# A two-pass decoder step on one core: the first weight pass keeps one token tile, the second takes three

## The chip, the cores and the metric

The kernel runs on 1 core of one Trainium2 chip. The metric is device time in microseconds (us) from the start of the program to its end; every figure below is of that core. A profiled execution records each instruction and each DMA packet of it.

## The reference

One layer of a hybrid decoder for 512 prompt tokens and 32 sample tokens (8 sequences of 4, each with 4096 tokens of history in a paged cache). Cut to what matters here:

```python
h = rms_norm(x, norm_g); proj = h @ w_in                  # 1024 -> 6656 columns
o_a = sb_attend(qa, ka, va)                               # stick-breaking attention, 8 heads
st, o_b = retention(qb, kb, vb)                           # 4 heads, state carried from tile to tile
merged = sigmoid(ga_pre) * (o_a @ w_a_up) + sigmoid(gb_pre) * (norm(o_b) * silu(gb)) @ w_b_up
x = x + merged @ w_out
h2 = rms_norm(x, norm_ffn_g)
q = (h2 @ w_q).reshape(T, 8, 2, 128); s = q . sub_keys    # 8 heads, 2 x 128 scores each
top 16 x 16 -> 16 experts per head and token: e, g = softmax(top)
x = x + sum_k (g * gelu(u_tab[e] . h2))_k * v_tab[e]_k    # rows of 4 KB, gathered
x = x + sigmoid(rms_norm(x) @ w_ple_gate) * (p_emb @ w_ple)
```

All of it is in float32. The sample tokens attend to their cache (32 pages of 128 tokens each) besides their own four tokens.

## The kernel before, in words

The prompt's 512 tokens are four tiles of 128 rows, numbered 0 to 3; the 32 sample tokens are a fifth, short tile, `PT`. The work up to the expert scores ("the mixer") has nine stages, in this order: N (norm and transposes), Q (the q, k, v projections of the attention), A (attention), R (projections of the retention, with rotation), T (retention), G (its gate), M (merge, the gated up-projections), O (`w_out`, residual, second norm) and K (expert queries and their scores). All weights, 23 blocks of 512 columns, most of them 2 MB, are streamed from memory through six buffers of 512 KB, once per pass. There are two passes, `GROUPS`: FIRST holds tiles 0, 1 and the sample rows through N to M and takes tiles 0 and 1 on through O and K; SECOND holds tiles 2 and 3, and takes the sample rows (whose merged rows it finds in memory, `sample_merge`) through O and K with them.

One projection of one tile is eight matmuls of 128x512 (`project`, L460); each float32 matmul is two PE records in the trace. For a tile, stages N to O have 144 such matmuls, K has 32.

In the first pass the sample's attention over its cache ("decode") runs beside the stages: 64 units, each with two gathers of key pages and two of value pages (512 KB each, L2497 on POOL), 16 PE transposes of keys (L820), score and value matmuls (L833, L888) and softplus chains on ACT and DVE.

After that come 34 "slots", of the expert layer: eight for each prompt tile (one per head) and two for the sample. In a slot the DVE takes the top 16 for the slot after next (`dve_topk`), PE turns its indices (`pe_turn_index`, L2257), POOL gathers 16 times 128 rows of `peer_u` and 16 times 128 rows of `peer_v`, 512 KB a gather (L2301), into one ring of 16 places, the DVE forms 16 dot products (L2202), and PE sums the weighted v rows (`pe_weigh`, L2290, four chunks a slot). The u rows of the next slot but one go into the places whose v rows PE has used; so no gather can run more than this far ahead.

The second pass is "background" of the slots. Each engine's program is one fixed order, made when the program is built: each stage's code is a generator that yields a due time in slots (`when`), and `Background.until(s)` takes in all steps due by slot `s` before the slot's own next step. Due times come from `STAGE_LENGTH`, weights of the stages, spread over `SPANS`: the second pass has slots 0.1 to 13.9. Nothing is reordered when it runs: an engine that waits for one step holds up all that stands behind it. `two_ago` lets a stage begin only when the stage two before it has ended on the other engines. The last part of the layer, the gates of the tiles ("L", `GATE_SLOT`), stands in slots 29.4 to 35.4.

SP issues the weight loads, input loads and stores in an order written out by hand, with waits between them (`drained`, `load_x`, `load_late_x`, `load_gain`, `load_keys`, `store_late`).

The expert scores of a tile (1 MB) wait in on-chip memory for their slots: `SCORES_AT`. Before the change the second tile's go to `SB_AT`, then out to memory (`second_tile_scores`) and back.

Of the kernel before, what the change touches and what calls it, by code (L numbers as in the profile page):

```python
# [7 lines left out]
F32 = mybir.dt.float32  # L8
# [6 lines left out]
P = 128  # L15
# [121 lines left out]
for items_, late_ in (([0, 1, PT], [0, 1]), ([2, 3], [2, 3, PT])):  # L137
    GROUPS.append(Group(len(GROUPS), items_, late_, list(GROUPS)))
# [21 lines left out]
def memory_of(q):  # L160

    f, b, h = F_AT, KV_AT, HREP_AT
    if q == 0:
# [8 lines left out]
                    SG=f + 7424, M=h + 4096, MTMP=h + 7680, PARTS7=h + 8704, SGA=h,  # L172
                    MT=f + 3328, H2=f + 5376, X=(b + 2048, b + 3072), GAIN=f + 8960, hT2=f + 3328,
                    KEYS=h + 1536, KEYT=f, QROW=f + 2048, QP=XB_AT)
    return dict(hT=f, X0=f + 8280, JUNK0=f + 2048,
                QT=f + 2048, SQ=f + 3072, QG=f + 4096, QK=f + 5120,
                Z=f + 3072, E=f + 6656, oaT=f + 9304,
                QBT=f + 2048, KBT=f + 3072, KB=f + 4096, QR=f + 5120, VB=f + 6144, RC=b, RS=b + 1024,
                SD=f + 5120, QS=f + 5376, KD=f + 5632, JUNK5=f + 5888, OBT=f + 2048, GATE=f + 5120,
                SG=f + 4096, M=f + 6144, MTMP=f + 5120, PARTS7=f + 2048, SGA=b + 3072,  # L180
                MT=f, H2=f + 6144, X=(b, b + 1024, b + 2048), GAIN=f + 9304, hT2=f, PARTS8=f + 2304,
                KEYT=f + 3072, QROW=f + 5120, QP=b)
# [10 lines left out]
def stage_units(g, s):  # L193
# [6 lines left out]
STAGE_LENGTH = {0: dict(N=10, Q=40, A=50, R=60, T=70, G=40, M=85, O=45, K=85),  # L200
                1: dict(N=10, Q=34, A=90, R=50, T=25, G=28, M=85, O=45, K=80)}
SPANS = {0: (-2.0, -1.0), 1: (0.1, 13.9)}


def stage_times():

    out = {}
    for g in GROUPS:
        lo, hi = SPANS[g.no]
        total = sum(STAGE_LENGTH[g.no].values())  # L210
        at = 0.0
        for s, length in STAGE_LENGTH[g.no].items():
            out[g.no, s] = (lo + (hi - lo) * at / total, (hi - lo) * length / total / stage_units(g, s))
            at += length
# [36 lines left out]
def bass_decoder_step(nc, ins, outs, consts):  # L251
# [4 lines left out]
    sd = nc.dram_tensor("second_tile_scores", (P, 2 * PEER_H * NKEY), F32, kind="Internal").ap()  # L256
    ctx = ExitStack()
    with ctx:
# [367 lines left out]
        kd_stored, sd_stored, sd_in = sem("kd_stored"), sem("second_scores_stored"), sem("second_scores_in")  # L626
# [397 lines left out]
        def pe_output(pe, g):  # L1024
# [4 lines left out]
            for i, t in enumerate(g.late):  # L1029
                yield when(q, "O", 0.3 * i)  # L1030
                for k in range(2):
                    turn_tile(pe, a["M"][:, i, k * 512:(k + 1) * 512], rows(t), turned[t, k], 4)
# [1627 lines left out]
```

## Time and profile before

| | |
|---|---|
| time, median of 3 runs (lowest to highest) | 2602.31 us (2590.07 to 2609.47) |
| time of the profiled execution; its span | 2608.34 us; 2606.1 us |
| busy: PE, POOL, DVE, ACT | 1709.9, 1507.8, 1269.2, 505.2 us |
| DMA: bytes, mean rate | 851.97 MB, 327 GB/s |
| gathers of peer rows | 1088, of 512 KB |
| mean granted TensorE clock | 0.817 |

A span is the time from the first to the last instruction. Busy is the union of an engine's recorded instructions; a busy PE can still be a PE at half its clock, which the granted clock tells (1.00 is 2.4 GHz, 0.5 is 1.2 GHz). The stretches used below are: the start, to 138.4 us; the stretch in which the decode runs, to 716.6 us; the end of the first pass, to the first index turn of the slots at 805.9 us; the stretch to the second pass's first transposes at 874.0 us; slots with background, to the first weigh step of slot 13 at 1646.6 us; the rest.

### The profile page before, as it was taken

The page shows a single profiled execution, that of the slowest core. Times are in us where ns is not written, and L with a number is a line of the kernel's source. Part 1 is how long each engine was busy: PE and PEld are TensorE (multiplying, and loading weights), DVE is VectorE, ACT ScalarE, POOL GpSimd, SP SyncE. Part 2 cuts the span into 40 slices and gives each one's busy share as a digit, 9 for nine tenths or more (in the row PEclk, how much of TensorE's full clock was granted, in tenths as well). Part 3 has the DMA queues.
Part 4 walks back from the last instruction along what each step waited for, and adds up shares of the span by engine and source line. Part 5 has one row for each costly group of instructions (what it writes and reads, how often), then busy time and mean ns, then how long its engine had stood idle before and what let it go on. Part 6 is the DMA issues. An engine that isn't in the chain of part 4 may idle for free.

```text
span 2606.1 us, 29446 instructions
## 1 busy us (share of the span) xinstructions
PE 1709.9 (66%) x10884; PEld 800.4 (31%) x10884; DVE 1269.2 (49%) x3203; ACT 505.2 (19%) x1062; POOL 1507.8 (58%) x1428
## 2 busy tenths in 40 slices
PE   6899889899989666776796879423231232326637
PEld 2555655554534334333232324100000000002212
DVE  2321321201215667756547564456757557575561
ACT  1533534433522123101011201000000000001211
POOL 1133443423326466756756665777777777777873
PEclk9999988899999787797998989656565665557778
DMA  6566896766878999899999998999999999999996
GB/s 215 180 211 233 298 345 240 262 215 241 287 251 287 333 370 341 303 384 353 370 383 405 400 370 329 373 343 402 381 383 365 344 378 383 389 357 374 351 405 243
DMA packets 269692, 851.97 MB, mean 327 GB/s; under 512 B 30896, under 2 KB 40400, under 8 KB 268912
## 3 DMA queue, kind: packets, MB, share of 16 engines
q0 software_dynamic: 197376, 715.22, 74.0%
q1 hardware_dynamic: 69776, 127.94, 13.7%
q10 hardware_dynamic: 2400, 6.95, 0.7%
q8 instruction: 88, 1.44, 0.2%
q14 instruction: 52, 0.43, 0.0%
HBM read 832.43 MB, written 17.56 MB: 326 GB/s over the span
## 4 chain that ended last, share of the span: by engine, by line
POOL 27%; PE 15%; DMA 10%; issue 8%; DVE 2%; ACT 1%; POOLq 0%; ACTq 0%; DVEq 0%
POOL arena L2301 26%; DMA arena<-in_peer_v_dram,arena 7%; PE ps L460 6%; PE ps L2290 4%; PE ps L1136 2%; DMA arena<-in_w_in_dram 1%; PE ps L1101 1%; POOL arena L2298 1%; DVE arena L2202 1%; DMA arena<-in_w_out_dram 0%; PE ps L782 0%; DMA arena<-in_peer_w_q_dram 0%; PE ps L780 0%; DMA arena<-in_peer_u_dram,arena 0%; PE ps L1068 0%
## 5 line engine op out<-in xcount | busy, mean ns | idle before, releaser
L2202 DVE CUSTOM_DVE_ANT_0 arena<-arena 128x1024 f32<-128x1024 f32 x544 | 645.6, 1224 | 447.2 <-DMA arena<-in_peer_u_dram,arena 441.2
L2301 POOL DMA_INDIRECT arena<-in_peer_u_dram,arena x544 | 608.1, 1118 | 326.0 <-issue 158.7
L2290 PE MATMUL ps<-arena 128*32 128x512 f32 x2176 | 376.0, 819 | 600.1 <-DMA arena<-in_peer_v_dram,arena 600.1
L2301 POOL DMA_INDIRECT arena<-in_peer_v_dram,arena x544 | 612.8, 1126 | 212.1 <-issue 159.8
L460 PE MATMUL ps<-arena 128*128 128x512 f32 (+1 forms) x1472 | 664.2, 604 | 19.6 <-DMA arena<-in_w_in_dram 9.6
L460 PEld LDWEIGHTS ps<-arena 128*128 128x128 f32 (+1 forms) x1472 | 270.6, 189 | 376.0 <-issue 343.7
L2290 PEld LDWEIGHTS ps<-arena 128*32 128x32 f32 x2176 | 79.1, 133 | 839.2 <-issue 838.4
L2497 POOL DMA_INDIRECT arena<-in_cache_v_dram,arena x128 | 125.2, 978 | 336.9 <-PE ps L888 315.9
L2497 POOL DMA_INDIRECT arena<-in_cache_k_dram,arena x128 | 121.3, 947 | 184.1 <-PE ps L820 145.2
L1321 ACT ACTIVATE arena<-ps 128x512 f32<-128x512 f32 x256 | 140.3, 594 | 283.5 <-PE ps L820 277.9
L820 PE MATMUL ps<-arena 128*128 128x128 f32 x1024 | 147.1, 287 | 33.9 <-ACT arena L1321 18.2
L820 PEld LDWEIGHTS ps<-arena 128*128 128x128 f32 x1024 | 117.3, 146 | 93.8 <-issue 70.3
L2265 ACT ACTIVATE arena<-ps 128x16 int32<-128x16 f32 x34 | 6.2, 182 | 567.9 <-PE ps L2257 567.9
L707 PE MATMUL ps<-arena 128*128 128x128 f32 (+1 forms) x352 | 55.0, 295 | 71.1 <-DVE arena L1677 26.3
L888 PE MATMUL ps<-arena 128*32 128x512 f32 x512 | 79.2, 651 | 6.6 <-DMA arena<-in_cache_v_dram,arena 6.4
L2257 PE MATMUL ps<-arena 128*32 128x8 f32 x1088 | 18.0, 191 | 96.6 <-DVE arena L2193 96.6
L707 PEld LDWEIGHTS ps<-arena 128*128 128x128 f32 (+1 forms) x352 | 42.9, 155 | 109.0 <-issue 42.0
L833 PE MATMUL ps<-arena 128*32 128x128 f32 x2048 | 75.2, 289 | 0.7 <-ACT arena L1321 0.7
L833 PEld LDWEIGHTS ps<-arena 128*32 128x32 f32 x2048 | 56.1, 115 | 15.5 <-issue 12.7
L1849 DVE COPY arena<-ps 128x1 f32<-128x1 f32 x16 | 2.5, 157 | 116.7 <-PE ps L859 116.7
L1136 PE MATMUL ps<-arena 128*128 128x512 f32 x128 | 57.5, 602 | 0.0
L2257 PEld LDWEIGHTS ps<-arena 128*32 128x32 f32 x1088 | 15.3, 132 | 130.1 <-DVE arena L2193 112.3
(223 smaller groups left out, 1712.3 us busy)
## 6 DMA issues: line engine op xcount, KB each, us to landing
arena<-in_w_in_dram SPq DMA_DIRECT2D x104, 512.0 KB, 8.8
arena<-in_peer_w_q_dram SPq DMA_DIRECT2D x32, 512.0 KB, 9.1
arena<-h_for_experts POOLq DMA_DIRECT2D x80, 128.0 KB, 9.7
arena<-in_peer_u_dram,arena POOLq DMA_INDIRECT x544, 8.8
arena<-in_peer_v_dram,arena POOLq DMA_INDIRECT x544, 7.6
arena<-in_w_b_up_dram SPq DMA_DIRECT2D x16, 512.0 KB, 9.1
arena<-in_w_out_dram SPq DMA_DIRECT2D x16, 512.0 KB, 7.4
arena<-in_x_prompt_dram SPq DMA_DIRECT2D x8, 512.0 KB, 6.2
```

Source lines behind the costliest of these rows:

```text
L460: last = pe.matmul(bank[0:rows(t), :], x[:, c, cs], weight(pe, g.no, name, c), start=(c == 0), stop=(c == nd - 1))
L707: last = pe.transpose(bank[:, k * P:k * P + n], src[0:n, k * P:(k + 1) * P], ident[0:n, 0:n])
L820: last = pe.transpose(bank[:, (2 * k + j) * P:(2 * k + j + 1) * P], KP[i % 2][a][:, j, hp * P:(hp + 1) * P], ident)
L833: last = pe.matmul(ps[32 * k:32 * k + 32, 6, r * P:(r + 1) * P].rearrange("p (j i) -> p j i", j=2), Qb[:, p // 2 % 2, hp, :], pages[:, k / ...
L888: last = pe.matmul(ps[32 * k:32 * k + 32, 7, :], AdT[:, r, j, a, :], VP[i % 2][a][:, j, :], start=(m == 0 and r == 0 and k > 0), stop=(m = ...
L1136: last = pe.matmul(bank[0:n, :], XT[:, c, 0:n], WG[k][:, c, :], start=(c == 0), stop=(c == DC - 1))
L1321: freed(act.activation(KPT[:, i % 2, 2 * half:2 * half + 2, 256 * a:256 * a + 256], src, ACT.Copy), use)
L2202: dve.tensor_tensor_reduce(ring[j], ring[j], HREP[:, g, :], 1.0, 0.0, ALU.mult, ALU.add, A16[:, p, 4 * g + a:4 * g + a + 1]).then_inc(u_us ...
L2257: last = pe.matmul(ps[32 * b:32 * b + 32, 5, g * 8:g * 8 + 8], ident[:, 32 * g:32 * g + 32], EG[:, p, :, 4 * b:4 * b + 4], start=True, sto ...
L2290: last = pe.matmul(ps[32 * g:32 * g + 32, V_SUM + n, :], DG[:, p, 4 * g + a, :], ring[4 * a + g][:, n * 512:(n + 1) * 512], start=(first_o ...
L2301: pool.indirect_dma_start(ring[j], None, table, bass.IndirectOffsetOnAxis(ap=IDX[:, i % 3, 4 * g + a:4 * g + a + 1], axis=0)).then_inc(row ...
L2497: pool.indirect_dma_start(dst.rearrange("p j n -> p (j n)"), None, cache, bass.IndirectOffsetOnAxis(ap=KIDX[:, at:at + 1], axis=0)).then_i ...
```

## The change

The first pass holds tile 0 and the sample, the second holds tiles 1, 2 and 3 (and the sample's O and K, as before). What goes with it:

- `SPANS` is now a list of pieces: in the second pass the stages N to O have slots 0.1 to 4.9, K has 4.9 to 9.0, since tile 1's scores are wanted for slot 8. `STAGE_LENGTH` gets new weights.
- On-chip places of the second pass are laid out anew; the rotated q of tile 1 to 3 has two buffers instead of one per tile, the products of the rotation one instead of two, so the rotation waits for PE's transposes two items back and for its own last result.
- Tile 1's scores go straight to their place, piece by piece, when tile 0's have been used. Tile 3's go to a place of the second pass and are copied on chip at slot 13 (`s3_in`). The way of the second tile's scores through memory is gone.
- SP: the second pass's input rows are loaded without the wait for that store; the input rows for the residual (`load_late_x`) and the gain after M has drained; the expert keys after the rows for the experts are stored; the state of the retention is stored before the weights of `gb1` are asked for.

The number of instructions on each engine, of gathers, and of weight loads stays as it is but for a few copies.

```diff
-for items_, late_ in (([0, 1, PT], [0, 1]), ([2, 3], [2, 3, PT])):
+for items_, late_ in (([0, PT], [0]), ([1, 2, 3], [1, 2, 3, PT])):
...
-STAGE_LENGTH = {0: dict(N=10, Q=40, A=50, R=60, T=70, G=40, M=85, O=45, K=85),
-                1: dict(N=10, Q=34, A=90, R=50, T=25, G=28, M=85, O=45, K=80)}
-SPANS = {0: (-2.0, -1.0), 1: (0.1, 13.9)}
+STAGE_LENGTH = {0: dict(N=10, Q=35, A=25, R=45, T=65, G=30, M=65, O=30, K=55),
+                1: dict(N=15, Q=50, A=100, R=75, T=40, G=42, M=125, O=65, K=110)}
+SPANS = {0: [("NQARTGMOK", -2.0, -1.0)], 1: [("NQARTGMO", 0.1, 4.9), ("K", 4.9, 9.0)]}
...
-                if t == 3:
-                    act.wait_ge(soft_put, FIRST_SLOT[1] + 2 * c + 2)
+                if t == 1:
+                    act.wait_ge(soft_put, 2 * c + 2)
...
+                if m and q:
+                    dve.wait_ge(r_rot, 2 * g.n0 + m)
...
+                if c == 0 and m >= 2:
+                    wait_full(dve, turn[m - 2])
...
                 drained(0, "K", "pe", "act")
-                sp.dma_start(sd, mem(SB_AT, 2 * PEER_H * NKEY)).then_inc(sd_stored, 16)
                 sp.wait_ge(kd_stored, 16)
-                sp.wait_ge(sd_stored, 16)
+                sp.wait_ge(xd_stored, 16 * FIRST.ln)
+                sp.wait_ge(h2_stored, 16 * FIRST.ln)
                 g, a = SECOND, AREA[1]
                 load_x(g)
                 load_weights(sp, 1, "gb0", 0)
-                drained(1, "R", "pe", "act", "dve")
-                sp.wait_ge(v_stored, 16 * TILES)
-                load_late_x(g)
...
                 sp.wait_ge(t_state, RH * PT)
                 sp.dma_start(outs["ret_prompt"][0, 0].rearrange("h d e -> d h e"), ST).then_inc(ret_stored, 16)
-                load_weights(sp, 1, "wo1", 0)
-                drained(1, "M", "pe", "dve")
+                sp.dma_start(a["M"][3][0:NS, :], md[0]).then_inc(ms_in, 16)
+                load_weights(sp, 1, "gb1", 0)
+                sp.wait_ge(ret_stored, 16)
+                sp.dma_start(a["SGA"][0:NS, :], md[1]).then_inc(ms_in, 16)
+                load_weights(sp, 1, "wo0", 1)
+                drained(1, "M", "pe", "act", "dve")
+                load_late_x(g)
                 load_gain(g)
-                load_keys(g)
                 load_weights(sp, 1, "wq0")
                 store_late(g)
+                sp.wait_ge(h2_stored, 16 * TILES)
+                wait_full(sp, plan[1, "O"][2][PT, 1])
+                load_keys(g)
                 load_weights(sp, 1, "wq3")
...
-                        if i + 2 == FIRST_SLOT[1] - 1:
-                            act.wait_ge(sd_stored, 16)
-                            act.dma_start(mem(SA_AT, 2 * PEER_H * NKEY), sd).then_inc(sd_in, 16)
+                        if i + 2 == FIRST_SLOT[2] - 1:
+                            act.dma_start(mem(SCORES_AT[3], 2 * PEER_H * NKEY), AREA[1]["S3"]).then_inc(s3_in, 16)
...
-                    if t != PT and i == BLOCKS[BLOCK_OF[i]][1][0] + 2:
+                    if t != PT and i == BLOCKS[BLOCK_OF[i]][1][0] + (2 if t else 6):
```

What moves, on PE, in the merge stage of the second pass. Before, where the merge stands, at slots 7 and 8; L2290 is one chunk of a slot's weigh step, L460 x8 one projection of one tile, L2257 an index turn, L470 and L485 the sample's part:

```order
L2290 MATMUL ps<-arena 32x512 x8
L460 MATMUL ps<-arena 128x512 x8
L2290 MATMUL ps<-arena 32x512 x8
L460 MATMUL ps<-arena 128x512 x16
L2290 MATMUL ps<-arena 32x512 x8
L460 MATMUL ps<-arena 128x512 x8
L2290 MATMUL ps<-arena 32x512 x8
L460 MATMUL ps<-arena 128x512 x16
L2257 MATMUL ps<-arena 32x8 x16
L460 MATMUL ps<-arena 128x512 x12
```

One or two projections stand between two chunks. Now the same stage, at slots 2 and 3 (lines are 12 higher in the later part of the file: L2302 is the weigh step, L2269 the index turn):

```order
L2302 MATMUL ps<-arena 32x512 x8
L460 MATMUL ps<-arena 128x512 x32
L2302 MATMUL ps<-arena 32x512 x8
L460 MATMUL ps<-arena 128x512 x40
L2269 MATMUL ps<-arena 32x8 x16
L460 MATMUL ps<-arena 128x512 x48
L2302 MATMUL ps<-arena 32x512 x8
```

Four to eleven projections stand between two chunks. In all, after the second pass's first transposes, PE has nine projections and some transposes ahead of slot 0's first chunk, and the rest of the stages N to O ahead of slot 4's second chunk.

On PE in the first pass, in the merge, one decode unit before (transposes of keys, L820; scores, L833; values, L888):

```order
L820 MATMUL ps<-arena 128x128 x8
L460 MATMUL ps<-arena 128x512 x8
L820 MATMUL ps<-arena 128x128 x8
L833 MATMUL ps<-arena 32x128 x16
L888 MATMUL ps<-arena 32x512 x4
L871 MATMUL ps<-arena 64x64 x16
L820 MATMUL ps<-arena 128x128 x8
L460 MATMUL ps<-arena 128x512 x8
L820 MATMUL ps<-arena 128x128 x8
L485 MATMUL ps<-arena 32x512
L470 MATMUL ps<-arena 32x512 x8
```

And now (lines 1 higher):

```order
L821 MATMUL ps<-arena 128x128 x16
L460 MATMUL ps<-arena 128x512 x4
L834 MATMUL ps<-arena 32x128 x16
L889 MATMUL ps<-arena 32x512 x4
L872 MATMUL ps<-arena 64x64 x16
L821 MATMUL ps<-arena 128x128 x16
L485 MATMUL ps<-arena 32x512
L834 MATMUL ps<-arena 32x128 x16
L884 MATMUL ps<-arena 32x512
L889 MATMUL ps<-arena 32x512 x4
L821 MATMUL ps<-arena 128x128 x16
```

A projection of a tile stood in each decode unit of the merge; now there are units that have none.

On SP, around the gate's weights in the second pass, before:

```order
L2339 DMA arena<-in_x_prompt_dram 128x1024 x2
L447 DMA arena<-in_w_in_dram 128x2x512 x28
L2347 DMA arena<-in_x_prompt_dram 128x1024 x2
L2347 DMA arena<-in_x_sample_dram 32x1024
L2440 DMA arena<-sample_merge 32x1024
L2441 DMA arena<-sample_merge 32x1024
L447 DMA arena<-in_w_in_dram 128x2x512 x4
L2444 DMA out_ret_prompt_dram<-arena 128x4x256
```

And now:

```order
L2351 DMA arena<-in_x_prompt_dram 128x1024 x3
L447 DMA arena<-in_w_in_dram 128x2x512 x28
L2450 DMA out_ret_prompt_dram<-arena 128x4x256
L2451 DMA arena<-sample_merge 32x1024
L447 DMA arena<-in_w_in_dram 128x2x512 x4
L2454 DMA arena<-sample_merge 32x1024
```

The last four pieces of the two gate blocks (`gb0`, `gb1`) stood ahead of the store of the state; now they stand behind it and its wait for the last state of the retention.

## Rows read from the trace of the kernel before

**Rows 1.** The page: PE, DMA busy tenths; an issue, us to landing.

```profile
PE   6899889899989666776796879423231232326637
...
DMA  6566896766878999899999998999999999999996
...
arena<-in_w_in_dram SPq DMA_DIRECT2D x104, 512.0 KB, 8.8
```

**Rows 2.** Stretches: start:end, length, busy us (records) by engine, clock, DMA share, GB/s.

```profile
0.00:138.40 138.40, 102.50 (x685) 60.25 (x687) 39.80 (x96) 52.79 (x107) 22.34 (x28) 0.98 0.59 195
138.40:716.60 578.20, 535.67 (x4656) 310.98 (x4653) 117.08 (x265) 235.67 (x454) 208.61 (x218) 0.96 0.73 261
716.60:805.90 89.30, 79.14 (x367) 35.13 (x365) 21.93 (x75) 22.26 (x39) 23.49 (x32) 0.94 0.70 231
805.90:874.00 68.10, 45.89 (x229) 25.00 (x229) 34.81 (x92) 16.55 (x38) 39.91 (x32) 0.88 0.97 375
874.00:1646.60 772.60, 590.16 (x2776) 266.35 (x2776) 489.31 (x1233) 119.20 (x257) 492.14 (x441) 0.86 0.95 358
1646.60:2604.00 957.40, 356.51 (x2178) 102.70 (x2178) 566.20 (x1445) 58.72 (x169) 721.27 (x680) 0.65 0.98 367
```

**Rows 3.** Seven slots without background, weigh step (L2290) alone: same columns, PE and PEld.

```profile
1760.50:2073.10 312.60, 83.15 (x448) 17.39 (x448) 0.61 0.99 378
```

**Rows 4.** PE groups, first 806 us: count | busy, mean ns | idle before.

```profile
L460 PE MATMUL ps<-arena 128*128 128x512 f32 x624 | 279.2, 600 | 2.7 <-DMA arena<-in_w_in_dram 2.0 <-DVE arena L1694 0.4 <-DVE arena L1714 0.2
L820 PE MATMUL ps<-arena 128*128 128x128 f32 x1024 | 147.1, 287 | 33.9 <-ACT arena L1321 18.2 <-DMA arena<-in_cache_k_dram,arena 14.3
...
L707 PE MATMUL ps<-arena 128*128 128x128 f32 (+1 forms) x132 | 19.9, 288 | 27.3 <-DVE arena L1677 24.6 <-DVE arena L2052 1.5 <-ACT arena L1551 0.7
...
L780 PE MATMUL ps<-arena 128*128 128x256 f32 (+1 forms) x20 | 6.8, 453 | 0.6 <-DVE arena L1764 0.6
...
L949 PE MATMUL ps<-arena 128*128 128x256 f32 x16 | 5.1, 403 | 0.3 <-ACT arena L1442 0.2
```

**Rows 5.** PE groups, slots with background, 874 to 1646.6 us.

```profile
L460 PE MATMUL ps<-arena 128*128 128x512 f32 (+1 forms) x768 | 349.7, 608 | 15.7 <-DMA arena<-in_w_in_dram 7.6 <-DMA arena<-in_w_out_dram 3.7 <-DVE arena L350 1.8
L2290 PE MATMUL ps<-arena 128*32 128x512 f32 x832 | 124.6, 712 | 108.5 <-DMA arena<-in_peer_v_dram,arena 108.5
L707 PE MATMUL ps<-arena 128*128 128x128 f32 (+1 forms) x160 | 23.8, 285 | 27.5 <-ACT arena L347 20.0 <-DVE arena L2052 3.8 <-DVE arena L1991 2.0
...
L1068 PE MATMUL ps<-arena 128*128 128x128 f32 (+1 forms) x96 | 13.0, 279 | 0.1
...
L2257 PE MATMUL ps<-arena 128*32 128x8 f32 x448 | 6.4, 180 | 10.1 <-DVE arena L2193 10.1
```

**Rows 6.** PE in order of time: start us, length us, line, names, count.

```profile
1377.37 14.00 PE L460 MATMUL ps<-arena 128*128 128x512 f32 x32
1391.30 1.93 PE L2290 MATMUL ps<-arena 128*32 128x512 f32 x16
```

**Rows 7.** Two stretches: end of the decode, and the second pass's merge.

```profile
643.90:716.60 72.70, 69.40 (x625) 39.19 (x625) 14.62 (x29) 35.70 (x61) 26.53 (x29) 1.00 0.82 293
1308.00:1400.00 92.00, 90.70 (x332) 35.52 (x325) 50.78 (x137) 15.83 (x23) 48.69 (x44) 1.00 1.00 388
```

**Rows 8.** DVE in order of time, around the first slot's scores.

```profile
848.90 0.17 DVE L2213 TENSOR_TENSOR arena<-arena 128x16 f32<-128x16 f32 x1
...
858.38 0.18 DVE L2186 SCALAR_TENSOR_TENSOR arena<-arena 128x16 f32<-128x16 f32 x1
```

**Rows 9.** PE's waits, 874 to 1646.6 us: total us, times, longest.

```profile
PE ps L2290 <- DMA arena<-in_peer_v_dram,arena: 108.5, 17, 25.0
PE ps L707 <- ACT arena L347: 20.0, 1, 20.0
PE ps L794 <- ACT arena L1289: 14.8, 4, 6.8
...
PE ps L768 <- issue: 0.2, 1, 0.2
```

More of the change, by code:

```diff
@@ L208, in stage_times @@
     for g in GROUPS:
[L209 to L214, printed above, removed]
+        for names, lo, hi in SPANS[g.no]:
+            total = sum(STAGE_LENGTH[g.no][s] for s in names)
+            at = 0.0
+            for s in names:
+                length = STAGE_LENGTH[g.no][s]
+                out[g.no, s] = (lo + (hi - lo) * at / total, (hi - lo) * length / total / stage_units(g, s))
+                at += length
     for t in GATE_ORDER:
@@ L667, in area @@
                           QBT=(RH, w), KBT=(RH, w), SD=(2, P), QS=(2, P), KD=(2, P), KB=(n, 512), VB=(n, D),
-                          RC=(2, 512), RS=(2, 512), QR=(n, 512), PARTS4=(512,), JUNK5=(RV,), SB=(2, RH, RV),
+                          RC=(2 - q_no, 512), RS=(2 - q_no, 512), QR=(2, 512), PARTS4=(512,), JUNK5=(RV,), SB=(2, RH, RV),
                           QM=(RH, DECB, NS), KM=(2, RH, P), QSs=(RH, NS), SDs=(RH, NS), OBT=(DC, w), GATE=(2, 512),
-                          PARTS6=(512,), SG=(n, 512), SGA=(D,), M=(3, D), MTMP=(2, 512), PARTS7=(512,), MT=(DC, wl), H2=(len(g.late), D),
+                          PARTS6=(512,), SG=(n, 512), SGA=(D,), MTMP=(2, 512), PARTS7=(512,), MT=(DC, wl), S3=(2 * PEER_H * NKEY,),
                           GAIN=(D,), hT2=(DC, wl), PARTS8=(512,), KEYS=(2 * PEER_H, P),
                           KEYT=(2 * PEER_H, P), QROW=(2, 512), QP=(2, 4, P))
-            out = {name: mem(at, *shapes[name]) for name, at in a.items() if name != "X"}
-            return dict(out, X=[mem(at, D) for at in a["X"]])
+            several = ("X", "M", "H2")
+            out = {name: mem(at, *shapes[name]) for name, at in a.items() if name not in several}
+            return dict(out, **{name: [mem(at, D) for at in a[name]] for name in several})
         AREA = [area(g) for g in GROUPS]
@@ L936, in pe_rope @@
                         pe.wait_ge(r_rot, 2 * g.n0 + m + 1)
-                        turn_tile(pe, a[("QR", "KB")[c]][:, g.items.index(t), :], rows(t), turn[m], RH)
+                        turn_tile(pe, a["KB"][:, g.items.index(t), :] if c else a["QR"][:, m % 2, :], rows(t), turn[m], RH)
         def pe_retention(pe, g):
@@ L1031, in pe_output @@
                 for k in range(2):
-                    turn_tile(pe, a["M"][:, i, k * 512:(k + 1) * 512], rows(t), turned[t, k], 4)
+                    turn_tile(pe, a["M"][i][:, k * 512:(k + 1) * 512], rows(t), turned[t, k], 4)
             yield when(q, "O", 1)
@@ L1041, in pe_output @@
                 for k in range(2):
-                    turn_tile(pe, a["H2"][:, i, k * 512:(k + 1) * 512], rows(t), turned2[t, k], 4)
+                    turn_tile(pe, a["H2"][i][:, k * 512:(k + 1) * 512], rows(t), turned2[t, k], 4)
         def pe_queries(pe, g):
@@ L1618, in act_gating @@
             yield when(t, "L", 1.2)
+            act.wait_ge(s3_in, 16)
             if t == PT - 1:
@@ L2025, in dve_merge @@
                     wait_free(dve, pr.use[c - 1, t])
-                    into, sg = a["M"][0:r, i, cs], a["SG"][0:r, i, :]
+                    into, sg = a["M"][i][0:r, cs], a["SG"][0:r, i, :]
                     tmp = into
@@ L2033, in dve_merge @@
                     dve.wait_ge(ms_in, 32)
-                    into, sg = a["M"][0:r, 2, cs], a["SGA"][0:r, cs]
+                    into, sg = a["M"][g.late.index(t)][0:r, cs], a["SGA"][0:r, cs]
                     tmp = sg
@@ L2149, in step @@
                     dve.wait_ge(own_step["dve"][0], n)
-            if BLOCK_OF[i] == 0:
-                wait_free(dve, plan[0, "K"][4][2 * (i // 2)])
-            elif BLOCK_OF[i] == 1 and first_of(i):
-                dve.wait_ge(sd_in, 16)
+            blk = BLOCK_OF[i]
+            if blk < 2:
+                items, scored = plan[blk, "K"][1], plan[blk, "K"][4]
+                wait_free(dve, scored[items.index((i % PEER_H // 2, blk))])
+            elif blk == PT - 1 and first_of(i):
+                dve.wait_ge(s3_in, 16)
             elif first_of(i):
```

50 lines of the change are left out of this document (25 added, 25 removed).

## The prediction

> **What bounds the kernel now.** I read the page's slices first: PE is at 8 to 9 tenths for the first twelve slices, the DMA engines at 9 from the fourteenth almost to the end [rows 1]. So two regimes: first PE, then DMA. The windows cut at the events of the program give them a size [rows 2]. In the stretch with the decode PE is busy 535.7 of 578.2 us, while the DMA engines move 261 GB/s. From 874.0 to 1646.6 us, thirteen slots with the second pass in their background, it is the other way round: DMA share 0.95 at 358 GB/s, PE busy 590.2 of 772.6 us. The reader should see that the slots hide most of the second pass: bare slots, of which seven take 312.6 us, 44.7 us each, at DMA share 0.99 [rows 3], stand against 59.4 us with background (772.6 / 13). A slot moves 32 gathers of 512 KB, 16.8 MB. But this cover is used up in places: in the second pass's merge PE is busy 90.7 of 92.0 us [rows 7]. So each regime has to be asked how much PE work leaves it, and how much room the other still has.
>
> **The change, part by part.** The order shows the same matmuls; what counts is where tile 1 and the slots now stand. The sum goes along the same cuts, for the profiled execution, whose span is 2606.1 us and whose time 2608.3; the median of the runs shown, 2602.3, is 6 us less, and I carry the difference over to it.
>
> *a. To the first index turn (805.9 us before).* PE is busy 102.5 + 535.7 + 79.1 = 717.3 us there, idle 88.6 [rows 2]. Tile 1's stages N to O leave. Its 144 matmuls are 288 records at 279.2 / 624 = 0.447 us: 129 us. Its 48 transposes at 19.9 / 132: 7 us [rows 4]. Its share of attention and retention: the two largest lines of these stages have 6.8 and 5.1 us for tiles 0 and 1 together, six others less than 5.1 each, so 12 to 42 us in all, of which tile 1 has some two thirds; I take 22. Sum 158 us. K gains nothing here: four K projections stand before the second index turn in either order. If PE's idle time stays, this part takes 805.9 - 158 = 648 us, the low end. Against it stands the decode, whose gathers don't get fewer. The stretch moved 261 x 578.2 = 151 MB; some 122 of the 158 us lie in it (not the three Q and two `w_out` projections), so at PE's pace it would take 456 us and need 331 GB/s. The fastest of its pieces that I found moved 293 GB/s [rows 7]. At that rate it takes 515 us, and the part 707 us, the high end. The slots show that 378 GB/s are possible [rows 3], so this end is no wall; but the decode has two buffers for each kind of page, and PE already waited 33.9 us for its transposes of keys, behind ACT and cache gathers [rows 4]. The end of the pass (one tile's merge, output, norm, queries in a row, with nothing of another tile between) also fills worse. I take **690 us**, nearer to the high end for these two reasons.
>
> *b. To the second pass's first transposes (68.1 us before).* Before, PE stood 20 us here for the tiles' rows [rows 9], which came after K's second tile and the store of its scores. Both are gone. What is next late is the DVE: slot 0's dot products end 43.0 us after the index turn, at 848.9, and the top 16 behind them at 858.6 [rows 8]; only then does its order have the norm. That makes 52.7 + 3 us: **56 us**, between 50 and 62.
>
> *c. Stages N to O of three tiles, up to slot 4's first chunk.* This is the term that decides. PE's background in the thirteen slots is 590.2 - 124.6 (weigh) - 6.4 (index) = 459 us [rows 2, 5]. Of it K of two tiles and the sample is 192 records of L460 at 349.7 / 768 = 0.455 (87 us), 48 transposes at 0.149 (7 us) and the scores, 13.0 us [rows 5]: 107 us. So N to O of two tiles and the sample is 352 us, and with tile 1's 158 us it is 510 us. Packed without gaps a record of L460 takes 14.00 / 32 = 0.4375 us [rows 6], 4% less than the mean here, since some of these now run at half clock (the granted clock is 0.86 in these slots [rows 2]). As the new order is dense I take 490 us. To it come four slots' chunks at four times 1.93 us each [rows 6] and index turns, 32 us. PE work: 522 us. For the gathers of four slots alone 4 x 44.7 = 179 us would do: here PE is the bound, and the DMA engines, with some 67 MB of rows and 38 MB of weights, wait. Then PE's own waits. In the thirteen slots they are 108.5 us for v rows, 20.0 for the input rows of part b, and sixteen smaller ones from 14.8 to 0.2 us, together 67 us [rows 9]. The first go: v rows have a third of a long slot to come. The others are of the chains of attention, retention and output; they grow with the third tile and shrink where a chunk's wait hid nothing. One is new: on SP the last four pieces of the gate's weights stand behind the state's store and its wait for the last retention step, so PE meets the gate without them once, for about a weight piece's 8.8 us from issue to landing [rows 1]. The rotation's new waits (one result and two transposes back) cost nothing, as projections of 7 us stand between; and the residual's rows, now behind M on SP, have `w_out`'s first three projections, 21 us, to land in (without these, 9 us more). I take 72 us, between 30 (none but the chains of attention) and 130 (twice those of before). Sum **594 us**, 552 to 652.
>
> On the clock, the rows say that sparse matmuls here lose 4%. The Trainium skill ("TensorE: Matmul & The Clock Gate", section "HAM oscillation — how this bites in real kernels") says that PE falls back to 1.2 GHz in waits for data and that dense matmuls keep it at 2.4. The trace agrees, by those 4%; by the clock of before the term would be 510 + 32 + 72 = 614 us, and this is inside its range.
>
> *d. Slots 4 to 12 (nine).* K's four blocks are spread over slots 4.9 to 9.0, about one projection of 7 us per chunk, some 40 us of PE per slot, below the slot's own time. So DMA is the bound again: 9 x 44.7 = 402 us, and for the other bytes, three blocks of queries' weights (6.3 MB), residual and norm rows stored, keys, scores, one tile's rows for the experts, some 14 MB at 378 GB/s [rows 3], 38 us: **440 us**, 425 to 460. The copy of tile 3's scores on ACT's queue at slot 13 moves 1 MB, as the copy of tile 1's did at slot 5 before, and costs nothing new.
>
> *e. From slot 13 to the end* nothing is changed: **957 us** [rows 2].
>
> Sum: 690 + 56 + 594 + 440 + 957 = 2737, and 2 us after the last cut: a span of 2739 against 2606, 133 us more. Of the median: **2735 us**, 5% slower. In words: part a gives back 116 us and part b 12, and c and d take 1034 us for thirteen slots that took 773.
>
> **The rivals.** *Hidden after all (faster).* PE is idle for 772.6 - 590.2 = 182 us in the thirteen slots, more than tile 1's 158. If this idle time took it, part c and d would stay at 773 us, and the sum 690 + 56 + 773 + 957 + 2 = 2478, of the median 2474. It speaks for it that PE's idle time there is mostly for v rows [rows 9], that is, free for other work. Against it stands where the work is put: the idle time is spread over thirteen slots, the order puts N to O into the first four. It decides from the point at which part c is under 594 - 133 = 461 us, and PE's own work in it, 522 us, is above that. It could only be if the busy time of matmuls were less than it looks, which the 14.00 us for 32 records speaks against. The same is in a rule of the Trainium skill ("Perfetto Trace Analysis", section "Optimization Strategy"): where the most-contended engine changes over time, interleaving the regimes may help. The kernel before does this in 773 us of slots; the change takes regimes apart, and the rule speaks against it with the sign of my sum.
>
> *Part a gains little (slower still).* If the decode keeps its 261 GB/s, the stretch keeps its 578 us, part a takes 648 + 122 = 770 us, and the median's time is 2815. For it: two buffers, and PE's waits for keys. Against: pieces at 293 GB/s with PE 69.4 of 72.7 us busy [rows 7].
>
> *No waits (about the same).* Part a at 648 us, part c at PE's 522 us: 2739 - 42 - 72 = 2625 us of span, 2621 of the median. For it: in the merge PE has 98% [rows 7]. Against: the attention's and retention's chains waited before with fewer tiles.
>
> **How the numbers follow.** My forecast has 0.80: parts a and c within their ranges. No waits 0.09, part a gains little 0.07, hidden after all 0.04. The time is 2735 us. For the range: the low ends of a and c together are 2735 - 42 - 42 = 2651, the high ends 2735 + 17 + 58 = 2810, and both at once are rare; I leave out the two rivals' far ends and give 2645 to 2810. Changes within 1% (2576 to 2628) can hardly be told from none here, as the three runs spread by 0.7%. Faster by more than that is the first rival: 0.04. Within 1% is the third rival for the greater part: 0.07. Slower 0.89.
>
> **What would show it.** After the change: the first index turn at 670 to 707 us, with the decode stretch at 280 to 300 GB/s; the second pass's first transposes some 56 us behind it; from there to slot 4's second chunk some 590 us with PE busy over 85%, granted clock near 1.00, DMA at about 180 to 200 GB/s, and no waits of PE for v rows; then slots of 45 to 55 us. Wrong I would be if slots 0 to 3 took less than 115 us each, or if the first part ended before 640 us.

## The result, and the profile after

The changed kernel takes 2708.0 us (median of 4 runs, 2705.5 to 2721.5), the kernel before 2605.9 us beside it (4 runs, 2590.1 to 2614.6): a ratio of 1.041, 95% interval 1.035 to 1.047. The predicted time was 2735 us, 1% more; of the loss itself, 133 us of span were predicted and 97 came. The profiled execution after has a span of 2703.5 us and a time of 2705.5 us.

The page's slices after, PE and DMA, which answer to [rows 1]:

```profile
PE   5988888988498998999798422322323232225647
...
DMA  7688978888964557657899999999999999999996
```

The DMA engines now have their hole in the twelfth to nineteenth slice, where PE is at 8 or 9, and are at 9 from the twenty-first to the last but one; before they were so from the fourteenth, but for two slices. The windows of after, cut at the events of [rows 2] and at the first weigh step of slot 4 (start, decode, end of the pass, to the second pass's first transposes, to slot 4, to slot 13, the rest):

```profile
0.00:64.20 64.20, 38.14 (x141) 16.11 (x142) 12.92 (x30) 12.82 (x26) 8.30 (x12) 1.00 0.77 262
64.20:600.30 536.10, 475.89 (x4794) 288.33 (x4791) 112.18 (x265) 246.89 (x473) 223.42 (x233) 0.95 0.84 299
600.30:675.20 74.90, 62.67 (x318) 27.86 (x316) 20.45 (x77) 17.32 (x31) 22.29 (x32) 0.95 0.84 283
675.20:723.70 48.50, 12.82 (x118) 7.82 (x117) 33.21 (x85) 10.23 (x26) 35.84 (x32) 0.66 1.03 404
723.70:1302.20 578.50, 533.22 (x2024) 265.24 (x2024) 250.75 (x574) 109.01 (x226) 155.46 (x142) 0.96 0.60 206
1302.20:1745.50 443.30, 241.30 (x1322) 90.03 (x1320) 273.63 (x727) 34.63 (x100) 317.06 (x298) 0.75 1.00 379
1745.50:2701.20 955.70, 357.79 (x2178) 103.20 (x2178) 565.58 (x1448) 58.77 (x169) 732.70 (x681) 0.66 0.97 362
```

The fifth row is the loss: in 578.5 us PE is busy 533.2, and the DMA engines move 206 GB/s, where thirteen slots before moved 358 [rows 2]. What PE waits for in this row (us in total, times, longest; the first entry is the gap between the input transposes themselves and, for 34.7 us, the one ahead of the window's start), then two of its groups:

```profile
PE ps L708 <- DVE arena L1683: 38.0, 3, 34.7
PE ps L795 <- ACT arena L1290: 15.6, 9, 6.0
PE ps L966 <- DVE arena L1952: 6.2, 8, 1.8
PE ps L781 <- DVE arena L1770: 5.9, 3, 3.4
PE ps L460 <- DMA arena<-in_w_in_dram: 4.9, 4, 2.6
```

```profile
L460 PE MATMUL ps<-arena 128*128 128x512 f32 x864 | 382.8, 600 | 8.6 <-DMA arena<-in_w_in_dram 4.9 <-DMA arena<-in_w_out_dram 1.9 <-DVE arena L350 1.0
L2302 PE MATMUL ps<-arena 128*32 128x512 f32 x256 | 31.5, 600 | 0.0
```

The weigh step (L2302) has no idle time here: the 108.5 us for v rows of [rows 5] are gone from these four slots. In the next stretch they are back:

```profile
PE ps L2302 <- DMA arena<-in_peer_v_dram,arena: 155.0, 23, 19.5
```

PE in order of time at the turn of the passes (start us, length us), and the end of the dot products of slot 0 on the DVE:

```profile
687.86 1.13 PE L1069 MATMUL ps<-arena 128*128 128x128 f32 x8 [0.78 <-ACT arena L1583]
723.67 1.94 PE L708 MATMUL ps<-arena 128*128 128x128 f32 x8 [34.68 <-DVE arena L1683]
```

```profile
712.76 0.17 DVE L2225 TENSOR_TENSOR arena<-arena 128x16 f32<-128x16 f32 x1
```

The wait is the one foreseen, for the DVE's top 16 and norm behind slot 0's dot products; these ended 37.6 us after the index turn instead of 43.0 [rows 8]. PE's two largest lines ahead of the first index turn, for [rows 4]:

```profile
L460 PE MATMUL ps<-arena 128*128 128x512 f32 x336 | 157.7, 623 | 4.9 <-ACT arena L1489 1.7 <-DMA arena<-in_peer_w_q_dram 1.3 <-DMA arena<-in_w_in_dram 1.0
L821 PE MATMUL ps<-arena 128*128 128x128 f32 x1024 | 150.7, 290 | 48.7 <-DMA arena<-in_cache_k_dram,arena 29.5 <-ACT arena L1322 17.4
```

### The profile page after: what moved, and what is told of

It reads as the page before. It is cut to its first block, busy times and chain, and to the rows that moved or that the text cites. A ratio compares the mean times of both kernels' runs of the same rounds, so it can differ in the third digit from the quotient of the medians.

```text
span 2703.5 us, 29449 instructions
## 1 busy us (share of the span) xinstructions
PE 1721.8 (64%) x10884; PEld 798.6 (30%) x10884; DVE 1268.9 (47%) x3203; ACT 489.7 (18%) x1048; POOL 1495.1 (55%) x1428
## 4 chain that ended last, share of the span: by engine, by line
POOL 29%; PE 19%; issue 10%; DMA 7%; DVE 2%; ACT 1%; POOLq 0%; ACTq 0%; SPq 0%; DVEq 0%
POOL arena L2313 29%; PE ps L460 11%; DMA arena<-in_peer_v_dram,arena 4%; PE ps L2302 3%; PE ps L1137 2%; DMA arena<-in_w_in_dram 1%; PE ps L1102 1%; DMA arena<-x_after_mixer 1%; POOL arena L2310 1%; DMA out_y_prompt_dram<-arena 1%; DVE arena L2214 1%; PE ps L783 0%; PE ps L708 0%; PE ps L781 0%; DMA arena<-in_w_out_dram 0%
## 5 line engine op out<-in xcount | busy, mean ns | idle before, releaser
L2313 POOL DMA_INDIRECT arena<-in_peer_u_dram,arena x544 | 616.8, 1134 | 399.7 <-PE ps L2302 220.3
L2313 POOL DMA_INDIRECT arena<-in_peer_v_dram,arena x544 | 591.8, 1088 | 379.3 <-DVE arena L2214 219.5
L2302 PE MATMUL ps<-arena 128*32 128x512 f32 x2176 | 386.2, 841 | 649.6 <-DMA arena<-in_peer_v_dram,arena 649.6
L460 PE MATMUL ps<-arena 128*128 128x512 f32 (+1 forms) x1472 | 662.5, 605 | 13.9 <-DMA arena<-in_w_in_dram 5.9
L460 PEld LDWEIGHTS ps<-arena 128*128 128x128 f32 (+1 forms) x1472 | 272.8, 190 | 378.2 <-issue 353.2
L2302 PEld LDWEIGHTS ps<-arena 128*32 128x32 f32 x2176 | 80.8, 136 | 899.5 <-issue 898.0
L2510 POOL DMA_INDIRECT arena<-in_cache_k_dram,arena x128 | 121.9, 952 | 145.6 <-PE ps L821 107.7
L821 PE MATMUL ps<-arena 128*128 128x128 f32 x1024 | 150.7, 290 | 48.7 <-DMA arena<-in_cache_k_dram,arena 29.5
L2269 PE MATMUL ps<-arena 128*32 128x8 f32 x1088 | 18.7, 194 | 115.6 <-DVE arena L2205 115.6
L889 PE MATMUL ps<-arena 128*32 128x512 f32 x512 | 77.4, 646 | 8.5 <-DMA arena<-in_cache_v_dram,arena 8.5
L2289 ACT ACTIVATE arena<-arena 128x16 f32<-128x16 f32 x34 | 7.3, 215 | 330.5 <-DVE arena L2228 330.4
L2046 DVE TENSOR_TENSOR arena<-ps,arena 128x512 f32<-128x512 f32 (+1 forms) x20 | 13.7, 686 | 104.8 <-PE ps L460 82.1
L2269 PEld LDWEIGHTS ps<-arena 128*32 128x32 f32 x1088 | 15.6, 137 | 150.4 <-DVE arena L2205 144.7
```

The lines of the kernel that those rows point to most:

```text
L460: last = pe.matmul(bank[0:rows(t), :], x[:, c, cs], weight(pe, g.no, name, c), start=(c == 0), stop=(c == nd - 1))
L821: last = pe.transpose(bank[:, (2 * k + j) * P:(2 * k + j + 1) * P], KP[i % 2][a][:, j, hp * P:(hp + 1) * P], ident)
L889: last = pe.matmul(ps[32 * k:32 * k + 32, 7, :], AdT[:, r, j, a, :], VP[i % 2][a][:, j, :], start=(m == 0 and r == 0 and k > 0), stop=(m = ...
L2269: last = pe.matmul(ps[32 * b:32 * b + 32, 5, g * 8:g * 8 + 8], ident[:, 32 * g:32 * g + 32], EG[:, p, :, 4 * b:4 * b + 4], start=True, sto ...
L2302: last = pe.matmul(ps[32 * g:32 * g + 32, V_SUM + n, :], DG[:, p, 4 * g + a, :], ring[4 * a + g][:, n * 512:(n + 1) * 512], start=(first_o ...
L2313: pool.indirect_dma_start(ring[j], None, table, bass.IndirectOffsetOnAxis(ap=IDX[:, i % 3, 4 * g + a:4 * g + a + 1], axis=0)).then_inc(row ...
```

## The experiments

Three theories stood at the start. Theory 1, of the prediction: the *place* costs; PE work is free only under slots that have idle PE time, and four slots have too little for three tiles. Theory 2: the *amount* costs; a third tile is more than the slots can hide, wherever it stands. Theory 3: transfers or chains of other engines set the pace of the dense stretch.

A measure for all of them, worked out from the traces: a slot goes from the first chunk of its weigh step to that of the next; its *background* is PE's busy time without weigh steps and index turns; *hidden* is background less what the slot took over a bare slot's 44.7 us [rows 3]. "N..O ends" is the due time, in slots, at which the stages N to O end; "first" is the first chunk of slot 0 in us (cuts at a chunk or an index turn stand 0.2 to 0.3 us ahead of its record, here and in the windows). The names are those of the runs below; "before" and "after" are the two kernels.

```
kernel               N..O ends   first   slots 0-12   background   hidden
before                 (11.4)    905.0      741.6         442        282
b9, two tiles            9.0     916.0      731.5         423        272
b7, two tiles            6.9     916.2      786.4         418        212
b5, two tiles            4.9     922.4      832.4         410        159
after, three tiles       4.9     801.0      944.5         570        206
a3, three tiles          2.9     833.4      959.8         545        166
a53, three tiles         5.3     803.9      963.7         574        191
l19, two tiles          12.4     897.7      695.0         368        254
```

**Two tiles in five slots.** The kernel before with the due times of after for N to O; in this family K stays where it was. (Left out of the diffs here and below: the loop that reads `SPANS` as a list of pieces.)

```diff
-SPANS = {0: (-2.0, -1.0), 1: (0.1, 13.9)}
+SPANS = {0: [("NQARTGMOK", -2.0, -1.0)], 1: [("NQARTGMO", 0.1, 4.9), ("K", 11.43, 13.9)]}
...
```

> The kernel before, two tiles in the second pass; only the due times move: stages N to O of the second pass get slots 0.1 to 4.9 instead of 0.1 to 11.4, K stays at 11.4 to 13.9. No instruction is added or removed. Theory 1 (place: PE work loses its cover where a few slots hold all of it): from the second pass's first transposes to slot 4, PE has 352 us of background and some 35 us of the slots' own, with 45 us of waits as in the changed kernel, 430 us; the nine slots behind it need 440 us (44.7 us each and 38 us for other bytes). 870 us for what took 773, so some 95 us slower, 2700 us. Theory 2 (amount: the third tile is more than the slots can hide, wherever it stands): nothing moves by more than 20 us here, 2590 to 2625 us.

Measured: 2731.5 us against 2608.2, ratio 1.048 (1.046 to 1.050). So no tile moved, and a loss as large as that of the change is there, 123 us. Its windows, from the second pass's first transposes to slot 4 and on to slot 13:

```profile
868.20:1317.50 449.30, 387.86 (x1567) 193.12 (x1568) 211.38 (x496) 81.94 (x160) 154.59 (x139) 0.94 0.72 255
1317.50:1754.80 437.30, 208.88 (x1211) 73.20 (x1209) 277.26 (x732) 30.43 (x91) 317.94 (x301) 0.72 0.98 369
```

449 us were expected to be 430, and 437 to be 440. The thirteen slots hid 282 us before and hide 159 now, 123 us less; some 32 us of their background have moved ahead of slot 0, which begins 17 us later. So the slots take 91 us more and the profiled execution 109 us (a span of 2714.8 for 2606.1); that the medians differ by 123 us too is chance. Theory 2 falls as the cause of a loss of this size.

**Two tiles in seven slots, and in nine.** The same line with 6.9 and with 9.0 for 4.9.

> As the run before it, with N to O of two tiles and the sample in slots 0.1 to 6.9. Theory 1: to slot 6 PE has 352 us of background, 52 us of the slots' own, 45 us of waits, 450 us; the other slots 6.1 times 44.7 and 38 us, 311 us. 761 us for what took 773, so no difference, 2580 to 2615 us: seven slots are about as much cover as two tiles need. Theory 2: no difference either. If it is slower by over 40 us, the cost is not in the cover but in the density itself.

> The kernel before with N to O of the second pass in slots 0.1 to 9.0, K as it was. In five slots the same work cost 123 us, in seven 57 us. If a slot hides a fixed 24 us of PE's background, as in those two (slot lengths less 44.7 us, taken from the background between its chunks): five slots hid 89, seven some 165, nine some 216 of 350 us, and the other slots are bare, so 2 slots more hide 48 us more: 2615 to 2630 us, some 10 us slower than the kernel before.

Measured: seven, 2665.0 us against 2608.2, ratio 1.021 (1.018 to 1.024); nine, 2610.9 against 2604.1, ratio 1.003 (1.001 to 1.006). The first expectation missed: it had no difference, and the run is 57 us slower. A part is its own slip: it counted 6.1 slots from slot 6 on where there are seven, 40 us. The rest is that the stretch to slot 6 took 490 us, not 450: PE waited 77 us in it where 45 were taken, 24.7 us of them for v rows again. The run lies beyond the 40 us at which this expectation would have blamed the density itself; without the slip it would have had 28 us, and what is beyond these is for the most part PE's waits. With hidden time per slot, the second came out near, 7 us slower for some 10 (its range of times began at 2615 us).

**Three tiles in three slots, and in 5.3.** After, with other bounds.

```diff
-SPANS = {... 1: [("NQARTGMO", 0.1, 4.9), ("K", 4.9, 9.0)]}
+SPANS = {... 1: [("NQARTGMO", 0.1, 2.9), ("K", 2.9, 9.0)]}
```

> The changed kernel with N to O of the three tiles in slots 0.1 to 2.9 instead of 0.1 to 4.9, and K in 2.9 to 9.0. Theory 1: PE has the same work ahead of it, less 2 slots' own 8 us, so that this stretch takes 563 us instead of 578, but two slots more stand behind it, at 44.7 us each, less up to 15 us since K is spread wider: 60 to 75 us slower than the changed kernel, 2765 to 2785 us. Theory 3 (transfers of the slots' rows set the pace of the dense stretch): two slots' rows less in it shorten it by as much as the two slots take behind it, so no difference, 2695 to 2720 us.

> The changed kernel with N to O in slots 0.1 to 5.3 instead of 4.9, K in 5.3 to 9.0. By a fixed 24 to 27 us per slot, 0.4 of a slot hides 10 us more; K's shorter stretch may take 5 of it back: 2692 to 2708 us, hardly to be told from the changed kernel. If it gains over 30 us, the end of the dense stretch is a threshold and not a slope.

Measured: three, 2746.7 us, ratio to the kernel before 1.052 (1.048 to 1.055), some 39 us over after; 5.3, 2712.9 us, ratio 1.042 (1.038 to 1.045), no different from after. Less cover costs, as theory 1 has it, but less than expected: two dense slots hid 57 us where four had hidden 108, so that each was worth 25 us and not 37, and K's six slots hid 14 us more than its four. The result lies between the ranges of the two theories, nearer to that of theory 1. More cover by 0.4 slots gave nothing: three of its slots (0, 2, 4) hid only 15, 21 and 12 us.

**Half the rows.** After, with half of each gather in the dense slots.

```diff
+            few = i < 4 if table is v_rows else 1 <= i < 5
+            r = 64 if few else 128
-            pool.indirect_dma_start(ring[j], None, table, ...IDX[:, i % 3, ...
+            pool.indirect_dma_start(ring[j][0:r, :], None, table, ...IDX[0:r, i % 3, ...
```

> The changed kernel, but the gathers of v rows of slots 0 to 3 and of u rows of slots 1 to 4 fetch 64 of 128 rows; the other 64 keep what was in the ring (part of the experts' sums of tile 0 is thus not computed from their rows). Theory 1: PE is the bound in the dense stretch, so it keeps its 578 us within 8 us, at 150 GB/s instead of 206; only slot 4 can gain some us: 2695 to 2712 us. Theory 3: some 33 of the 119 MB go, a quarter of the stretch, and it takes 430 to 500 us: 2550 to 2630 us.

Measured: 2703.0 us, ratio to the kernel before 1.036 (1.033 to 1.039). The dense stretch:

```profile
733.80:1309.50 575.70, 530.45 (x2023) 264.70 (x2024) 252.48 (x579) 110.76 (x230) 142.07 (x142) 0.96 0.52 153
```

575.7 us at 153 GB/s for 578.5 at 206: the slots' gathers had room to spare, and theory 3 falls for them.

**Half the columns.** After, with less PE work and the same transfers.

```diff
+                m = 256 if g.no == 1 and name[:2] != "wq" else 512
-                last = pe.matmul(bank[0:rows(t), :], x[:, c, cs], weight(pe, g.no, name, c), ...
+                last = pe.matmul(bank[0:rows(t), 0:m], x[:, c, cs], weight(pe, g.no, name, c)[:, 0:m], ...
```

> The changed kernel, but each projection of a tile in the second pass's stages Q to O multiplies 256 of the 512 columns of its weights (the other half of each result is left from earlier work); weights and gathers are moved as before. Theory 1 (PE is the bound of the dense stretch): L460 is 383 us there, some 185 us of it go, and the stretch falls from 578 us to 395 to 420 us, when the transfers (119 MB at 379 GB/s, 314 us) still hide behind it: 2520 to 2550 us. Theory 3 (transfers or the chains of the other engines set the pace): the stretch stays over 500 us, and the time over 2620 us.

Measured: 2574.9 us (one run). The dense stretch, and one of PE's waits in it (lines are 1 higher in this run):

```profile
726.50:1172.00 445.50, 365.20 (x2023) 273.64 (x2024) 250.06 (x575) 109.68 (x227) 158.44 (x142) 0.91 0.74 267
```

```profile
PE ps L461 <- DMA arena<-in_w_in_dram: 27.4, 15, 4.4
```

PE's busy time fell by 168 us and the stretch by 133. The sign and most of the size are those of theory 1, though stretch and time lie some 25 us above its ranges. The other 35 us are PE's waits, 80 us in all for 45; 22.5 us of them are waits for these weights (27.4 us, 4.9 in after), which the expectation left out.

**Half the pages.** After, for part a.

```diff
+                    r = 64 if i >= 2 else 128
-                    pool.indirect_dma_start(dst...("p j n -> p (j n)"), None, cache, ...KIDX[:, at:at + 1]...
+                    pool.indirect_dma_start(dst...("p j n -> p (j n)")[0:r, :], None, cache, ...KIDX[0:r, at:at + 1]...
```

> The changed kernel, but from unit 2 on each page gather of the decode fetches 64 of 128 partitions (the rest is left from the unit two before, so the sample's attention is not computed from its own pages). What is asked: does PE or do the page gathers set the pace of part a, 675 us? If PE with short waits: its waits for pages, 29.5 and 8.5 us, go, and the first index turn comes at 630 to 650 us, the time is 2660 to 2685 us. If the gathers set the pace behind other engines' waits too: all of PE's 60 idle us of the decode stretch go, 610 to 625 us, and 2640 to 2655 us. If neither: within 10 us of the changed kernel.

Measured: 2703.1 us (one run), first index turn at 678.2 us (675.2 in after). The decode stretch, and PE's longest wait in it; in after this wait is 29.5 us in 17 pieces:

```profile
64.20:600.30 536.10, 474.62 (x4788) 289.78 (x4786) 112.00 (x265) 247.42 (x473) 213.37 (x234) 0.94 0.72 186
```

```profile
PE ps L821 <- DMA arena<-in_cache_k_dram,arena: 28.2, 14, 4.7
```

186 GB/s instead of 299, and neither the stretch nor the wait moved: the transposes of keys begin between 63.7 and 599.6 us here, in after between 64.4 and 600.1. So the decode's bytes set nothing in part a that this run can tell. What the waits for pages hang on, if not on bytes (the time to issue a gather and have it land, or the moment at which POOL may issue it), was not tried. The page of after has POOL idle ahead of these gathers for the most part behind PE's own use of the pages, which points to the second without showing it:

```profile
L2510 POOL DMA_INDIRECT arena<-in_cache_v_dram,arena x128 | 124.1, 970 | 248.1 <-PE ps L889 226.5
L2510 POOL DMA_INDIRECT arena<-in_cache_k_dram,arena x128 | 121.9, 952 | 145.6 <-PE ps L821 107.7
```

**The opposite of the change.** If a slot hides some 25 us of PE whatever its load, background should stand in more slots, not in fewer. In the kernel before only the scores of tile 3 are wanted late, and those of tile 2 piece by piece from slot 14 on. So K can go on into slots that are bare:

```diff
+            elif BLOCK_OF[i] == 2:
+                items, scored = plan[1, "K"][1], plan[1, "K"][4]
+                wait_free(dve, scored[items.index((i % PEER_H // 2, 2))])
...
-SPANS = {0: (-2.0, -1.0), 1: (0.1, 13.9)}
+SPANS = {0: [("NQARTGMOK", -2.0, -1.0)], 1: [("NQARTGMO", 0.1, 12.4), ("K", 12.4, 19.0)]}
...
```

> The kernel before, two tiles in the second pass, which is now spread wider: N to O in slots 0.1 to 12.4 (11.4 before), K in 12.4 to 19.0 (13.9 before); each pair of slots of tile 2 waits for its own scores instead of for all of K. If cover is what counts, the opposite of the change gains: the thirteen slots had 773 us at 358 GB/s, and their bytes need 730 us at the bare slots' 379, so at most 43 us are to be had; K's 107 us of PE and 6 MB go in part to slots that are bare now. I expect half of it: 15 to 30 us faster, 2580 to 2595 us. If the transfers were already the only bound: no difference.

> As the run before it, with N to O in slots 0.1 to 12.0 and K in 12.0 to 17.0: less spread, so some 10 to 25 us faster than the kernel before, if cover is what counts; no difference if the transfers are the only bound.

> The kernel before with its old due times; only the slots of tile 2 wait for their own scores instead of for all of K. Due times still put all of K ahead of slot 14, so nothing can start earlier: no difference, 2595 to 2620 us. If it is faster by over 1%, the gain of the wider spread came from this wait and not from cover.

> The kernel before with the slots' own waits, N to O where they were (0.1 to 11.4) and K in 11.4 to 19.0 instead of 11.4 to 13.9. K alone then is 5 slots longer; in the run with both moved, slots 0 to 12 took 695 us instead of 742 and slots 13 to 17 241 instead of 243. If it is K's wider spread that gains: 2560 to 2580 us; if it is the stages N to O: 2595 to 2610 us.

The run with K to slot 17 has 12.0 for 12.4 and 17.0 for 19.0; that with the wait alone has the first three lines only; that with K alone has 11.43 for 12.4. Measured, each against the kernel before: K to slot 19, 2556.1 us, ratio 0.982 (0.979 to 0.985); to slot 17, 2574.7 us, 0.989 (0.986 to 0.992); the wait alone, 2602.5 us, 0.999 (0.996 to 1.002); K to slot 19 with N to O unmoved, 2575.0 us, 0.988 (0.985 to 0.992). So the wait gives nothing by itself, the wider K 1.2%, and one slot more for N to O some 0.6% on top. The best of them is 51 us faster than the kernel before (2607.2 us beside it), and thus than both kernels. Its windows, slots 0 to 12 and 13 to 17:

```profile
897.70:1592.70 695.00, 491.95 (x2395) 218.82 (x2393) 456.73 (x1159) 94.68 (x215) 472.75 (x430) 0.84 1.00 381
1592.70:1833.30 240.60, 139.72 (x764) 54.77 (x764) 153.90 (x415) 19.82 (x58) 190.88 (x180) 0.78 1.02 389
```

Slots 0 to 12 took 741.6 us before, slots 13 to 17 243.4 with no background at all: here they take 240.6 with 87 us of it, and the DMA share is 1.00 and 1.02. The expected gain of at most 43 us was too low: 381 and 389 GB/s are more than the 379 that it took for the limit, slots 0 to 12 moved some 265 MB for 268 (695.0 us at 381 GB/s for 741.6 at 362), and slot 0 began 7 us earlier. With K to slot 17 the gain, 32 us, was above its range of 10 to 25 too.

## Why the prediction was right

The forecast was the case that came, in sign, mechanism and range. Its size was too large, 133 us of span for 97: *a*, *b* and *c* were each too long, by 38 us together. By its steps, in the profiled execution:

| step | before | predicted | after |
|---|---|---|---|
| a, to the first index turn | 805.9 | 690 | 675.2 |
| b, to the first transposes | 68.1 | 56 | 48.5 |
| c, N to O, to slot 4 | c and d together | 594 | 578.5 |
| d, slots 4 to 12 | 772.6 | 440 | 443.3 |
| e, slot 13 to the end | 957 | 957 | 955.7 |

*a* was mis-sized by 15 us, in both of its halves, whose errors of 17 and 32 us offset each other in part. Tile 1's PE work was worked out as 158 us; PE's busy time fell by 141 (717.3 to 576.7). Some 8 of these 17 us are L460, whose 288 records took 121.5 us with them and not 129 (those that stay have 0.469 us each, not 0.447). The rest is mostly a slip of method: the 158 us are added up from lines (by lines PE's time fell by some 154), and where records of two lines overlap, its busy time counts the overlap once. PE's idle time rose by 10 us, from 88.6 to 98.5, where 42 were allowed. The high end, 707 us, rested on the decode's gathers as a second bound at 293 GB/s. That was no ceiling even before the change: the sixth slice of the page of before, 326 to 391 us, has 345.

```profile
GB/s 215 180 211 233 298 345 240 262 215 241 287 251 287 333 370 341 303 384 353 370 383 405 400 370 329 373 343 402 381 383 365 344 378 383 389 357 374 351 405 243
```

Half the pages then showed that bytes are no bound of the decode here. The rival with the decode at 261 GB/s fell with the result: the stretch moved 299.

*b* came 7.5 us early, below its range of 50 to 62; 5.4 us of it are the dot products of slot 0, which were done sooner, with the DMA engines at 404 GB/s for 375 before. The wait is the one named.

*c* decided, as it was said to. PE's work was 533 us where 522 was predicted: the granted clock was 0.96, short of the 1.00 expected, and L460's records took 0.443 us, between the 0.4375 and 0.455 of the two prices. PE's waits were 45 us where 72 was taken: those of the chains of attention (15.6 us, 14.8 before) did not grow with the third tile, and the gate's weights cost at most 4.9 us, not 9. So 11 us too little of work and 27 too much of waits offset each other in part. The slots 0 to 3 took 115.4, 107.7, 163.5 and 114.7 us, 125 in the mean; the bound named for being wrong was 115 for each, and two of the four lie below it. Half rows and half columns showed that PE is the bound here, and five slots for two tiles that the place alone can cost as much. The rival "hidden after all" needed part c under 461 us; it took 578.5.

*d* and *e* held within 3.3 us, though slots 4 to 12 took 42.2 to 60.5 us where 45 to 55 were named.

What the prediction did not see is a simpler form of its own step. It compared PE's work with PE's idle time over thirteen slots, and then said that four slots are too few; the table above gives the price directly. In 30 slots of these traces with more than 50 us of background (up to 215), hidden time is 12 to 36 us, 28.7 in the mean, and it is no higher in the thirteen with over 70 us (14.6 to 34.4, mean 27.3) than in the others. A bare slot of 44.7 us has (312.60 - 83.15) / 7 = 32.8 us in which PE does not weigh [rows 3]; in the dense slots of after the weigh step takes 31.5 / 4 = 7.9 us where a bare slot's takes 11.9, and an index turn 0.4, which leaves some 36 us to hide in, less PE's waits for other things. Where PE is the bound, this follows from what "hidden" means; what the runs add is how much the waits take of it. So after hides 206 us where before hid 282, though its background is 128 us more; slots 0 to 12 become 128 + 76 = 203 us longer (rounded), the way to slot 0 becomes 104 us shorter, the rest changes by 2, and the span is 97 us longer. Five of its slots, 8 to 12, have no background and hide nothing. By the same table the amount is not free either: had after hidden the 282 us of before, its 128 us more of background would still outweigh the 104 us by which slot 0 comes earlier, by some 24 us. No run spreads three tiles over thirteen slots, so this part is worked out and not shown. With N to O in the first five slots in both kernels, after stands at 1.041 and two tiles in five slots at 1.048, with intervals that just meet; the two also differ in where K stands and in SP's order, so tile 1's own move is not isolated.

The rule of the Trainium skill ("Perfetto Trace Analysis", section "Optimization Strategy"), that interleaving regimes may help, agrees with the runs on both sides: taking them apart cost 4.8% with two tiles, mixing them wider gained 1.8%.

## What to carry to other kernels

Work that hides under another engine's stage has a price per step, not per stage: take a bare step, read the idle time of the engine that would do the work, and multiply by the number of steps that the work really stands in. That is about the most that can hide: here it gave 33 us a slot, and the dense slots hid 28.7 in the mean. Before moving work from one regime to another, look at what deadline it gets there; here tile 1's deadline at slot 8 drew all of the second pass into the first nine slots, and that cost more than the first pass gave back. The opposite move, later deadlines for the same work, gained 1.8% with a finer wait and new due times.

## What was not expected of the hardware

- Slots 13 to 17 moved 389 GB/s with K's background beside them and 381 without it (by the windows of the kernel with K to slot 19 and of the kernel before), against 378 in the bare slots of [rows 3]; a DMA share of 0.99 there was thus not yet the most that the DMA engines can move.
- Halving the bytes of the page gathers left the wait for them at 28 us (29.5), and a gather's busy time on POOL at 0.91 us for keys (0.95): for these gathers bytes are not what is waited for.
- The first index turn came between 795.2 and 805.9 us in eight kernels whose due times up to it are the same. In the five kernels with the first pass of after it came between 668.2 and 685.3 us. Neither spread is explained by any of these runs, and a few us of part a can thus not be told from chance.
